# Norm stage of a hybrid attention and MoE layer: x also loaded as turned tiles, one transpose a tile spreads the root

### Which function is being tuned?

```python
def rms_norm(x, g):
    xf = x.astype(jnp.float32)
    y = xf * lax.rsqrt(jnp.mean(xf * xf, axis=-1, keepdims=True) + EPS)
    return (y * g.astype(jnp.float32)).astype(x.dtype)
...
        h = rms_norm(x, norm_mix_g[layer])
        proj = h @ w_in[layer]
        qa, ka, va, qb, kb, vb, gates = jnp.split(proj, IN_SPLITS, axis=-1)
```

### What was edited?

The host also lays out x as 16 turned tiles (`x_tiles`: channel on the partition, 8 x 128 along it) and g as 128 x 8. SP loads each tile twice, as rows (for the squares alone) and turned, into three slots. GpSimd multiplies the turned tile by g in place. TensorE makes one transpose a tile (`spread_rstd`), of the inverted root repeated along 128 columns, so that PSUM holds the 128 roots of the tile on every partition; VectorE multiplies the turned tile by them, in place. `take_hi` and `take_lo` read the turned tile in SBUF. The transpose of tile n+2 stands in the middle of `values(n)`. The order of the work and the waits of SP, ScalarE and VectorE change with it. The core of the diff (left out: arguments handed through, declarations of semaphores):

```diff
-        NX, KP = 2, KD // 2
+        NX, NXT, KP = 2, 3, KD // 2
         xt = sb("nt_x", [P, NX, D])
-        h = sb("nt_h", [P, 2, D])
+        xT = sb("nt_xT", [P, NXT, KD, P])
...
-        g_bc = sb("nt_g", [P, D])
+        gT = sb("nt_gT", [P, KD])
...
-        pt = c.enter_context(nc.psum_tensor("nt_ps", [P, 2, KD, P], F32))
+        p_rstd = c.enter_context(nc.psum_tensor("nt_ps_rstd", [P, 2, TC], F32))
...
+            def load_xT(n):
+                sp.dma_start(xT[:, n % NXT, :, :], x_tiles[n, :, :, :]).then_inc(xT_in[n % NXT], 16)
...
             load_x(0)
-            sp.dma_start(g_bc[:, :], g.partition_broadcast(P)).then_inc(g_in, 16)
             sp.dma_start(ident[:, :], ident_d).then_inc(ident_in, 16)
+            load_xT(0)
+            sp.dma_start(gT[:, :], g).then_inc(g_in, 16)
+            load_wv(0)
             load_x(1)
-            for q in range(KP):
-                load_wv(q)
+            load_wv(1)
+            load_xT(1)
+            load_wv(2)
+            load_wv(3)
+            load_xT(2)
             for n in range(NT):
                 if n + NX < NT:
-                    sp.wait_ge(h_ready, n + 1)
+                    sp.wait_ge(sq_done, n + 1)
                     load_x(n + NX)
+                if n + NXT < NT:
+                    sp.wait_ge(lo_done, n + 1)
+                    load_xT(n + NXT)
                 if n in (2, 3):
...
+            pool.wait_ge(g_in, 16)
+            for n in range(NT):
+                pool.wait_ge(xT_in[n % NXT], (n // NXT + 1) * 16)
+                nc.gpsimd.tensor_tensor(xT[:, n % NXT, :, :], xT[:, n % NXT, :, :],
+                                        gT[:, :].unsqueeze(2).to_broadcast([P, KD, P]), ALU.mult).then_inc(xg_ready, 1)
...
             def take_hi(n):
-                act.wait_ge(transposed, n + 1)
-                nc.scalar.copy(hT_hi[n // 4][:, :, n % 4 * P:(n % 4 + 1) * P], pt[:, n % 2, :, :]).then_inc(hi_done, 1)
+                act.wait_ge(h_ready, n + 1)
+                nc.scalar.copy(hT_hi[n // 4][:, :, n % 4 * P:(n % 4 + 1) * P], xT[:, n % NXT, :, :]).then_inc(hi_done, 1)
...
             square(0)
+            round_wv(0)
             square(1)
-            round_wv(0)
             take_hi(0)
             round_wv(1)
             round_wv(2)
             round_wv(3)
+            square(2)
             for n in range(NT):
-                if n + 2 < NT:
-                    square(n + 2)
                 if n + 1 < NT:
                     take_hi(n + 1)
+                if n + 3 < NT:
+                    square(n + 3)
                 take_v(n)
...
+            def invert(n):
                 v = n % 2
                 dve.wait_ge(rms_ready, n + 1)
+                if n >= 2:
+                    dve.wait_ge(spread, n - 1)
                 nc.vector.reciprocal(rstd[:, v:v + 1], rms[:, v:v + 1]).then_inc(rstd_ready, 1)
...
+            def normalise(n):
+                dve.wait_ge(spread, n + 1)
+                dve.wait_ge(xg_ready, n + 1)
+                nc.vector.tensor_tensor(xT[:, n % NXT, :, :], xT[:, n % NXT, :, :],
+                                        p_rstd[:, n % 2, 0:P].unsqueeze(1).to_broadcast([P, KD, P]),
+                                        ALU.mult).then_inc(h_ready, 1)
...
-                nc.vector.tensor_tensor(hT_lo[t][:, :, cols], pt[:, n % 2, :, :], hT_hi[t][:, :, cols],
+                nc.vector.tensor_tensor(hT_lo[t][:, :, cols], xT[:, n % NXT, :, :], hT_hi[t][:, :, cols],
...
+            invert(0)
             normalise(0)
-            normalise(1)
             split_wv(0)
             take_lo(0)
+            invert(1)
             split_wv(1)
             split_wv(2)
+            normalise(1)
             split_wv(3)
+            invert(2)
             for n in range(NT):
+                if n + 1 < NT:
+                    take_lo(n + 1)
                 if n + 2 < NT:
                     normalise(n + 2)
-                if n + 1 < NT:
-                    take_lo(n + 1)
+                if n + 3 < NT:
+                    invert(n + 3)
                 split_v(n)
...
-            def turn(n):
-                pe.wait_ge(h_ready, n + 1)
+            def spread_rstd(n):
+                pe.wait_ge(rstd_ready, n + 1)
                 if n >= 2:
-                    pe.wait_ge(lo_done, n - 1)
-                for k in range(KD):
-                    last = nc.tensor.transpose(pt[:, n % 2, k, :], h[:, n % 2, k * P:(k + 1) * P], ident[:, :])
-                last.then_inc(transposed, 1)
+                    pe.wait_ge(h_ready, n - 1)
+                nc.tensor.transpose(p_rstd[:, n % 2, 0:P], rstd[:, n % 2:n % 2 + 1].to_broadcast([P, P]),
+                                    ident[:, :]).then_inc(spread, 1)
...
+                    if k == KD // 2 and n + 2 < NT:
+                        spread_rstd(n + 2)
...
-            turn(0)
+            spread_rstd(0)
+            spread_rstd(1)
             for n in range(NT):
-                if n + 1 < NT:
-                    turn(n + 1)
                 values(n)
```

More of the change, by code:

```diff
@@ L73, in __call__, with norm_and_values @@
         self.eng.wait_ge(self.sem, self.base + self.n)
-def norm_and_values(nc, x, g, ident_d, wv_d, hT_hi, hT_lo, vhl, stage, next_tiles, next_in, stored):
+def norm_and_values(nc, x, x_tiles, g, ident_d, wv_d, hT_hi, hT_lo, vhl, stage, next_tiles, next_in, stored):
     with ExitStack() as c:
@@ L100, in norm_and_values @@
         x_in = [sem(f"nt_x_in{v}") for v in range(NX)]
+        xT_in, xg_ready = [sem(f"nt_xT_in{v}") for v in range(NXT)], sem("nt_xg_ready")
         wv_in = [sem(f"nt_wv_in{q}") for q in range(KP)]
@@ L105, in norm_and_values @@
         sq_done, eps_set, rms_ready = sem("nt_sq_done"), sem("nt_eps_set"), sem("nt_rms_ready")
-        rstd_ready, h_ready = sem("nt_rstd_ready"), sem("nt_h_ready")
-        transposed, hi_done, lo_done = sem("nt_transposed"), sem("nt_hi_done"), sem("nt_lo_done")
+        rstd_ready, spread, h_ready = sem("nt_rstd_ready"), sem("nt_spread"), sem("nt_h_ready")
+        hi_done, lo_done = sem("nt_hi_done"), sem("nt_lo_done")
         v_done, v_rounded, v_split = sem("nt_v_done"), sem("nt_v_rounded"), sem("nt_v_split")
@@ L192, in _ @@
         def _(dve):
-            def normalise(n):
+            def invert(n):
                 v = n % 2
                 dve.wait_ge(rms_ready, n + 1)
+                if n >= 2:
+                    dve.wait_ge(spread, n - 1)
                 nc.vector.reciprocal(rstd[:, v:v + 1], rms[:, v:v + 1]).then_inc(rstd_ready, 1)
[L197 to L203, removed]
+            def normalise(n):
[4 more added lines that the diff above has]
+                                        ALU.mult).then_inc(h_ready, 1)
             def take_lo(n):
@@ L2534, in _, with build @@
             all_pairs(pe, visit)
-def build(nc, x, g1, w_in, w_vb, w_gate, b_gate, g_q, g_k, sinks, table, wp, wo, g2, g2T, wr, b_all, w_exp,
+def build(nc, x, x_tiles, g1, w_in, w_vb, w_gate, b_gate, g_q, g_k, sinks, table, wp, wo, g2, g2T, wr, b_all, w_exp,
           ident, pair_ones, neg_ident, mask, onehot, cst_d, out):
@@ L2561, in build @@
                 hT_lo = [h0_lo] + [chunk(f"h{t}_lo", c1) for t in range(1, NC_)]
-                nt_sems = norm_and_values(nc, x, g1, ident, w_vb, hT_hi, hT_lo, vhl, stage, w_in, ip_w_in, vhl_stored)
+                nt_sems = norm_and_values(nc, x, x_tiles, g1, ident, w_vb, hT_hi, hT_lo, vhl, stage, w_in, ip_w_in, vhl_stored)
                 ip_sems = projection_and_banded_attention(nc, w_in, hT_hi, hT_lo, projF, qk_hi, qk_lo, hT_d, table, onehot,
@@ L2641 @@
         "x": a["x"][0, ::-1],
-        "g1": a["norm_mix_g"][0],
+        "x_tiles": a["x"][0, ::-1].reshape(NT, P, KD, P).transpose(0, 3, 2, 1),
+        "g1": a["norm_mix_g"][0].reshape(KD, P).T,
         "w_in": tiles(w_cols),
```

### What did one profiled run look like?

How to read it: one execution, slowest core, us unless ns; L and a number is a source line. 1 busy time by engine, 2 the same in 40 slices (tenths; PEclk the granted TensorE clock), 3 DMA queues, 4 the chain that set the end, 5 groups by cost and what they waited for, 6 DMA issues and landing times. The chain is left out here.

```text
span 2434.8 us, 40509 instructions
## 1 busy us (share of the span) xinstructions
PE 2363.0 (97%) x13820; PEld 1946.3 (80%) x13820; DVE 1561.2 (64%) x2208; ACT 1414.4 (58%) x2563; POOL 678.7 (28%) x713
## 2 busy tenths in 40 slices
PE   8999999979999999999999999996999999999997
PEld 7788777758888888888879999995777777777776
DVE  5400455548877777777766433447878878787875
ACT  5311777747776666666663211223577777676775
POOL 0000222125444444444420000000233333333332
PEclk9999999999999999999999999998999999999999
DMA  6454344487756565655347333434899999999995
GB/s 208 132 190 183 115 134 133 133 246 235 221 190 210 174 197 172 189 191 165 113 144 255 123 126 122 137 110 166 316 352 362 357 357 369 346 367 347 369 353 169
DMA packets 198744, 534.41 MB, mean 219 GB/s; under 512 B 20472, under 2 KB 73288, under 8 KB 194128
## 3 DMA queue, kind: packets, MB, share of 16 engines
q1 hardware_dynamic: 174320, 446.43, 53.2%
q0 software_dynamic: 24288, 86.19, 11.8%
HBM read 408.22 MB, written 124.32 MB: 219 GB/s over the span
## 5 line engine op out<-in xcount | busy, mean ns | idle before, releaser
L1113 POOL TENSOR_TENSOR sb_sig<-sb_sig,sb_R 128x512 f32<-128x512 f32 (+1 forms) x320 | 341.2, 1066 | 408.5 <-DVE sb_R L1053 408.4
L2320 DVE TENSOR_TENSOR w_region<-ex_w,w_region 128x1024 fp32r<-128x1024 f32 x266 | 304.9, 1217 | 0.0
L1053 DVE TENSOR_TENSOR_SCAN sb_R<-sb_z,sb_R,sb_zeros 128x512 f32<-128x512 f32 x192 | 245.6, 1279 | 58.4 <-ACT sb_z L981 58.2
L2097 ACT CAST w_region<-ex_w 128x1024 fp32r<-128x1024 f32 x264 | 254.1, 1051 | 0.0
L993 ACT CAST sb_aT_hi<-sb_pst 128x512 fp32r<-128x512 f32 (+1 forms) x320 | 168.3, 526 | 133.4 <-PE sb_pst L1142 130.0
L1061 DVE TENSOR_TENSOR sb_aT_lo<-sb_pst,sb_aT_hi 128x512 fp32r<-128x512 f32 (+1 forms) x320 | 192.2, 601 | 51.8 <-ACT sb_aT_hi L993 49.8
L980 ACT ACTIVATE sb_sig<-sb_z 128x512 f32<-128x512 f32 (+1 forms) x320 | 172.5, 539 | 85.3 <-PE sb_z L1135 83.9
L54 PE MATMUL ex_ps_h<-w_region,ex_x_hi 128*128 128x512 f32 x544 | 219.2, 403 | 2.4 <-DVE ex_x_lo L2315 2.4
L56 PE MATMUL ex_ps_h<-w_region,ex_x_lo 128*128 128x512 f32 x544 | 212.9, 391 | 0.0
L55 PE MATMUL ex_ps_h<-w_region,ex_x_hi 128*128 128x512 f32 x544 | 212.8, 391 | 0.0
L54 PE MATMUL ip_ps<-h_hi,ip_w_hi 128*128 128x512 f32 x448 | 181.8, 406 | 3.5 <-DVE ip_w_lo L630 3.5
(11 more groups left out here) (429 smaller groups left out, 5851.1 us busy)
## 6 DMA issues: line engine op xcount, KB each, us to landing
ex_w<-in_w_exp SPq DMA_DIRECT2D x402, 512.0 KB, 8.7
sb_w_hi<-wg_d SPq DMA_DIRECT2D x48, 512.0 KB, 3.6
sb_w_lo<-wg_d SPq DMA_DIRECT2D x48, 512.0 KB, 4.6
gates<-sb_go SPq DMA_DIRECT2D x64, 256.0 KB, 3.8
mo_gates<-gates SPq DMA_DIRECT2D x64, 256.0 KB, 4.2
nt_x<-in_x SPq DMA_DIRECT2D x16, 512.0 KB, 4.0
vhl<-nt_vo SPq DMA_DIRECT2D x16, 512.0 KB, 5.1
qk_hi<-ip_out_hi SPq DMA_DIRECT2D x32, 256.0 KB, 2.6
```

What stands on the lines that cost most here:

```text
L1053: nc.vector.tensor_tensor_scan(R[:, r, first + 1:first + width + 1], z[:, j % 3, 0:width], zeros[:, 0:width], start, ALU.mult, ALU.max).th ...
L1113: nc.gpsimd.tensor_tensor(sig[:, j % 5, 0:width], sig[:, j % 5, 0:width], R[:, r, first:first + width], ALU.mult).then_inc(a_done, 1)
L2097: nc.scalar.copy(wu_hi[:, j, :], wr[:, j, :]).then_inc(up_rounded, 1)
L2320: nc.vector.tensor_tensor(wu_lo[:, j, :], wr[:, j, :], wu_hi[:, j, :], ALU.subtract).then_inc(up_split, 1)
```

### What were the times without the change?

| | us |
|---|---|
| median of 3 runs | 2437.66 (2436.28 to 2443.43) |
| span of the profiled execution | 2434.8 |
| TensorE busy in it | 2363.0 (97%) |
| norm stage, first to last pass of the values | 13.48 to 114.47 |
| granted TensorE clock, mean of the span | 0.988 |

### Faster or slower?

The kernel now needs 1.1% more time.

The changed kernel takes 2464.88 us (median of 4 runs, 2463.94 to 2465.6) against 2438.02 of the kernel before on the same chips (4 runs): ratio 1.0108, interval 1.0097 to 1.012, or 26.9 us more. The forecast was 18.8 more, in a range of 8 to 36 more. The mechanism came as forecast; its size was 8 us short, and about half of what was missing lies ahead of the ring, in the start.

What follows compares the result with a forecast made beforehand. TensorE bounded the old kernel; the change was to make a closed store-wait loop the bound. A later start, nine more rounds of 8.32 and 16.4 for three tiles end the stage at 133.3, 18.8 later: 2456.5 us, range 2446 to 2474.

Steps and rivals of the forecast that it cites:

- the ring: Norm stage: store landing, `take_v`, `take_hi`, `take_lo`, next store wait in a closed loop, 8.32 us a tile; chance 0.75.
- the start: First tiles: x of tile 2 lands later in the new load order, so `values(1)` starts at 21.9, 1.1 us later.
- SP's order as the step that decides: SP's loop: `store_v(n-3)` now stands behind the wait for `take_lo(n)`, which closes a loop of 8.32 us a tile.
- the last tiles running free: End of the stage: store 10 waits for no lo part, so the last three tiles take 3 x 5.46 = 16.4 us.
- the gap's clock: TensorE idles 2.8 us a round; a low clock afterwards makes passes 6.9 us, under 8.3, so it costs nothing.
- the first store: Round n = 3: the store of values, behind two transfers, lands after 7.9 us, at 39.2.
- I cost it at nothing: GpSimd's multiplication by g, 2.4 to 2.5 us a tile, was claimed to add no time.
- the landing of x of tile 2: Start: x of tile 2 becomes the tenth full load, not the eighth, and lands at 17.4.
- Slack in the ring: Rival: the store's slot is free in time, TensorE is the bound, 2428 us; chance 0.07.
- no change: Rival: stores land after 3.2 to 3.8 us, rounds take 6.4 to 7.0, between 0 and 7 us; chance 0.06.
- Longer rounds: Rival: the store shares DMA engines with the rows load, lands after up to 7.9, rounds 11.1, 2482 us; chance 0.08.
- The port: Rival: each `take_lo` waits for a whole GpSimd multiplication, rounds grow by 2.4 us, 2480 us; chance 0.04.

Runs made afterwards that it cites:

- The first experiment: The changed kernel with the store of tile n-3 moved to the head of SP's round, ahead of both waits: 2440.91 us, ratio 1.001 to the kernel before.
- the second: The kernel before with one wait added, so the store of tile n-3 waits for the lo part of tile n: 2458.89 us, ratio 1.0088.
- the last experiment: Changed kernel with store and rows loaded earlier, g applied by VectorE, start reordered, g loaded over ScalarE's queue: 2430.42 us, ratio 0.9969 to the kernel before.

### Why was the prediction right, and where its size was not?

**Right.** SP's order as the step that decides; each link of the ring (8.32 forecast, 8.37 in a clean round); the wait of `take_v` passing from the passes to the store; the last tiles running free; the gap's clock hidden by the store wait. The first experiment shows the cause by taking the late store out (24 of 26.9 us gone), the second by putting it alone into the old kernel (21.4 us). The time fell into the range because the mean landing, for which the range was made, stayed within its 4.0 to 6.5. All terms below but that of the first store missed on the same side, so this isn't owed to errors that cancel.

**The terms that were mis-sized,** against the 7.4 us by which the stage ends later than 133.3:

- *The start, 3.85 of them.* `take_lo(4)` ended at 45.85, not at 42.0. The step that failed is "I cost it at nothing", of GpSimd's multiplication: that held for the rounds, where a port was thought of, and not for the start, where it was not looked for. There `split_wv` and `take_lo`, both with two SBUF operands, stood beside it and took up to 2.84. It cost 2.4: 1.3 in the reciprocal of tile 2, and 1.1 in `take_lo(3)`, which took 2.36 and ended at 34.9, not at 30.4. The second term is the landing of x of tile 2, 1.7 later than forecast. Together they let `values(1)` start at 25.0 against 21.9, twice the bound of "1.5 later still". The first store took 0.7 back by landing after 7.2, not 7.9.
- *The rounds, 2.8.* Nine of them took 77.7 instead of 74.9. The nine landings are 5.2, 5.1, 5.3, 5.1, 6.9, 5.2, 5.2, 5.0 and 5.3, mean 5.37 against 5.1: 2.4 us. The other links, 0.05 longer, give the rest.
- *The last three tiles, 0.8.* 17.2 against 16.4. The passes are slower than those of the kernel before. The first and the last pass of tile 15:

```profile
134.99 0.39 PE L54 MATMUL nt_pv<-nt_wv_hi,h_hi 128*128 128x512 f32 x1
...
140.35 0.39 PE L56 MATMUL nt_pv<-nt_wv_hi,h_lo 128*128 128x512 f32 x1
```

They lie 23 steps apart, 0.233 each, where the prediction read 0.227 from the earlier trace rows; the granted clock is 1.00 in both. Over 72 passes that is 0.45. The rest is the transpose that still stands in tile 13 and the edges of the tiles. Without the ring a tile takes 5.71 instead of the 5.55 forecast for the same reason: 24 x 0.233 = 5.60, and 0.11 for the transpose, which was forecast at 0.1. So it was the step of a pass that was off, and not the price of the transposes.

**The rivals.** Slack in the ring, or no change: refuted by the ten waits. Longer rounds with a landing of 7.9: of the nine stores that close a round the slowest took 6.9. The port: not in the rounds, as argued by the ring's own times (GpSimd is done at 60.2, the next lo part starts at 61.44), but in the start, 2.4 us; the rule of the Trainium skill (GPSIMD Engine Reference, section Specifications) that the prediction weighed was the right warning, looked for in one place only. The cover of the low clock held with less to spare than forecast: 7.5 busy in a round of 8.4, where at most 6.9 had been reckoned.

**Left open.** Why one of these nine lands after 6.9; the kernel before has one of 6.4 that nobody waits for. Why x of tile 2 came late: in six traces with the same first loads its square starts at 18.1 to 19.4, so part of the 1.7 differs from execution to execution. The DMA engines moved only 154 GB/s from 5.5 to 7.0, behind the load of g, and 397 from 7 to 14; the kernel before moved 381 in that time, and the kernel of the last experiment, with g on ScalarE's queue, 243. That one moves other things as well, so it does not settle this. Why the passes start 0.233 apart: so they do in tile 15 of every kernel with the turned load, while both kernels without it have 0.227, and no experiment separates what differs. A third slot of `vo`, which would also open the ring, was not tried.

### What carries over to other kernels?

A queue that issues in order makes every item behind a new wait as late as that wait: list what stands behind it, and for each item who needs it next, by when, and whether the one that needs it feeds the wait. If so, a ring has closed, and its links, summed one by one, are the time of a round, however idle all engines look. And when an operand moves from PSUM to SBUF, look at what GpSimd does beside it in each stretch of the kernel, the start included.

### What did the runs show of the hardware that was not expected?

- A VectorE subtraction of two SBUF tiles (1.22 us) and a GpSimd multiplication (1.90) that meet run one after the other: 2.84 and 2.82. A VectorE multiplication with one operand in PSUM kept its 1.20 beside the same work.
- A 512 KB store landed after 3.2 us with nothing else on the queue, after 3.7 to 3.8 (medians) with a load behind it, after 5.1 (median) behind one load and after 7.2 behind two. Moving the store ahead of the load took 1.3 us of landing off a round.
- With a gap in every round the granted clock did not settle: behind gaps of 2.4 to 3.6 us the rounds had a mean of 0.79 to 0.83, behind gaps of 0.8 to 1.0 they had 1.00, and for most of the stage the two kinds took turns.
- At the same granted clock of 1.00 the passes of 512 columns start 0.227 us apart in the two kernels without the turned load, and 0.233 apart in those with it. The cause is open.
